# Asking for half of the output projection's weights earlier: one entry of an ordered list is moved

## The diff under test

In the written order, `load5` is moved from its place between `pv103` and `ao10` to a place between `pi01` and `xtr7`. No other entry changes its place relative to the others; the lines are only broken anew.

```diff
-    qa10 v20 ctr6 pg01 qr11 sq8 pim qr20 sc000 qa20 pi00 pi01 xtr7 pv000 xtr8 sc001 xs7 sc010 xs8 sq9 sc011 win00
+    qa10 v20 ctr6 pg01 qr11 sq8 pim qr20 sc000 qa20 pi00 pi01 load5 xtr7 pv000 xtr8 sc001 xs7 sc010 xs8 sq9 sc011
...
-    pg11 mean10 pv103 load5 ao10 v30 op000 win12 op001 win13 v22 mean11 pg10 qa21 pm10 sc112 xtr9 ssq0 op010 qr31
+    sc111 v31 pg11 mean10 pv103 ao10 v30 op000 win12 op001 win13 v22 mean11 pg10 qa21 pm10 sc112 xtr9 ssq0 op010
```

More of the change, by code:

```diff
@@ L52 @@
     xtr6 qa01 sq7 lat5 cn3 lat6 ctr3 ga10 cn4 ctr4 ga01 v01 load6 v12 cn5 qa11 ga00 qa00 qr10 ctr5 cn6 pg00 ga11
-    qa10 v20 ctr6 pg01 qr11 sq8 pim qr20 sc000 qa20 pi00 pi01 xtr7 pv000 xtr8 sc001 xs7 sc010 xs8 sq9 sc011 win00
-    pv001 v10 win01 v21 win02 mean00 qr21 v11 lat7 win03 lat8 pi10 sc100 pv010 xs9 ao00 pi11 mean01 ctr7 pv011 cn7
-    sc101 cn8 ctr8 sc102 ao01 pm00 ot0 sc103 pm01 sc110 qa30 win10 pv100 qa31 win11 pv101 qr30 pv102 y sc111 v31
-    pg11 mean10 pv103 load5 ao10 v30 op000 win12 op001 win13 v22 mean11 pg10 qa21 pm10 sc112 xtr9 ssq0 op010 qr31
-    op011 fin0 pm11 pv110 xs10 sq10 xtr10 v32 sc113 ssq1 pv111 fin1"""
+    qa10 v20 ctr6 pg01 qr11 sq8 pim qr20 sc000 qa20 pi00 pi01 load5 xtr7 pv000 xtr8 sc001 xs7 sc010 xs8 sq9 sc011
+    win00 pv001 v10 win01 v21 win02 mean00 qr21 v11 lat7 win03 lat8 pi10 sc100 pv010 xs9 ao00 pi11 mean01 ctr7
+    pv011 cn7 sc101 cn8 ctr8 sc102 ao01 pm00 ot0 sc103 pm01 sc110 qa30 win10 pv100 qa31 win11 pv101 qr30 pv102 y
+    sc111 v31 pg11 mean10 pv103 ao10 v30 op000 win12 op001 win13 v22 mean11 pg10 qa21 pm10 sc112 xtr9 ssq0 op010
+    qr31 op011 fin0 pm11 pv110 xs10 sq10 xtr10 v32 sc113 ssq1 pv111 fin1"""
 HOT = {
```

## The program it belongs to

```python
u = rmsnorm(h, norm_g) @ w_in           # split: pool_in, pool_gate, c_q, c_kv, k_r, attn_gate
pool_out = silu(pool_gate) * pool_mixer(pool_in, pool_w, pool_scale)
q = rmsnorm(c_q, q_norm_g) @ w_q_b      # 4 heads, rotary part beside it
kv = rmsnorm(c_kv, kv_norm_g) @ w_kv_b
attn_out = silu(attn_gate) * mla_attention(...)      # block-causal by chunks of 64
mix = concatenate([pool_out, attn_out], axis=-1) @ w_out       # w_out is 1024 x 1024
return rmsnorm(h + mix, final_norm_g)   # meta tokens dropped
```

## Baseline

| what | value |
|---|---|
| time, median of 3 | 343.0 us (342.93 to 343.67) |
| the profiled execution's own time | 342.06 us |
| its span, slowest core (core 1) | 340.5 us |
| spans of cores 0 to 7 | 338.9, 340.5, 336.9, 339.7, 339.1, 337.3, 337.3, 338.9 us |
| TensorE matmuls, busy on core 1 | 317.5 us (93%) |
| TensorE idle just before an L567 matmul, released by the transfer of w_out | 3.7 us on core 1, 2.8 on core 0, none on cores 2, 5 and 6 |
| granted TensorE clock, core 1, 92 to 97 us | 0.73 of full speed |
| eight L567 matmuls later in core 1's chain of waits (99.92 us) | 1.73 us |
| DMA engines, mean busy, core 1, slice 59.6 to 68.1 us and the two after it | 0.3, 0.8, 0.9 |
| TensorE busy, core 1, 88.2 to 92 us | 0.13 of 3.80 us |
| w_out requests, q0 (software-driven queue) | 4 of 512 KB, median 12.5 us to landing |

### One profiled run, no edit

One profiled execution on the slowest core, in us unless ns is written; L12 is line 12 of the kernel. 1 busy time (PEld: TensorE's weight loads), 2 busy tenths in 40 slices (PEclk: granted clock), 3 DMA queues, 4 the chain that ended last, 5 costly groups with the idle time before them and its releaser, 6 DMA issues.

```text
span 340.5 us, 8055 instructions; the slowest of 8 cores (336.9 to 340.5 us)
## 1 busy us (share of the span) xinstructions
PE 317.5 (93%) x2378; PEld 200.5 (59%) x2378; DVE 215.9 (63%) x464; ACT 202.9 (60%) x430; POOL 62.4 (18%) x129
## 2 busy tenths in 40 slices
PE   5898799989499999999999999999999999999990
PEld 2354356847356755766676656856677656865650
DVE  1338726799578689767876687465674466056735
ACT  2676763676334684487447756566657557675624
POOL 5554840125002130012001200020000000000002
PEclk9999899999899999999999999999999999999997
DMA  6999999389925935481345041420035002500113
GB/s 137 190 245 193 208 228 185 89 168 242 203 56 179 246 89 154 142 196 21 94 132 163 2 95 64 156 62 2 1 126 156 0 2 85 134 2 1 61 65 123
DMA packets 29227, 39.99 MB, mean 117 GB/s; under 512 B 19553, under 2 KB 20081, under 8 KB 29186
## 3 DMA queue, kind: packets, MB, share of 16 engines
q1 hardware_dynamic: 26594, 31.87, 33.8%
q0 software_dynamic: 2448, 7.08, 13.3%
q10 hardware_dynamic: 144, 0.52, 0.5%
HBM read 33.70 MB, written 8.39 MB: 124 GB/s over the span
## 4 chain that ended last, share of the span: by engine, by line
PE 81%; DMA 5%; ACT 4%; issue 3%; POOL 3%; DVE 2%; DVEq 0%; ACTq 0%; SPq 0%; POOLq 0%
PE bank L625 17%; PE bank L532 15%; PE bank L567 15%; PE bank L645 8%; PE bank L514 8%; PE bank L456 6%; DMA wo<-w_o 4%; PE bank L485 2%; PE bank L496 2%; PE bank L590 2%; DMA xt<-meta 1%; PE bank L425 1%; PE bank L507 1%; ACT sq L683 1%; PE bank L542 1%
## 5 line engine op out<-in xcount | busy, mean ns | idle before, releaser
L758 ACT ACTIVATE pTb<-bank 128x512 bf16<-128x512 f32 x128 | 74.9, 597 | 35.2 <-PE bank L625 32.5
L625 PE MATMUL bank<-qr,keys 128*128 128x512 bf16 (+1 forms) x160 | 54.6, 357 | 0.0
L625 PE MATMUL bank<-qa,keys 128*128 128x512 bf16 (+1 forms) x160 | 54.5, 357 | 0.0
L645 PEld LDWEIGHTS bank<-Vaug,pTb 128*128 128x128 bf16 x512 | 38.6, 98 | 21.2
L645 PE MATMUL bank<-Vaug,pTb 128*128 128x129 bf16 x512 | 48.3, 220 | 0.0
L1037 POOL TENSOR_SCALAR stat<-stat 128x1 f32<-128x1 f32 (+1 forms) x31 | 7.3, 234 | 207.3 <-DVE junk L1015 159.6
L977 DVE TENSOR_TENSOR y<-bank,y 128x512 f32<-128x512 f32 x28 | 19.3, 689 | 23.6 <-PE bank L567 23.6
L567 PE MATMUL bank<-wo,poT 128*128 128x512 bf16 x112 | 29.6, 388 | 3.7 <-DMA wo<-w_o 3.7
L532 PE MATMUL bank<-xnT,wpg 128*128 128x256 bf16 x256 | 29.6, 273 | 0.7 <-DVE qa L868 0.7
L514 PE MATMUL bank<-wag,xnT 128*128 128x512 bf16 x128 | 30.2, 379 | 0.0
L532 PE MATMUL bank<-xnT,wpi 128*128 128x256 bf16 x256 | 29.9, 273 | 0.0
(11 more groups left out here) (121 smaller groups left out, 521.6 us busy)
## 6 DMA issues: line engine op xcount, KB each, us to landing
xt<-x SPq DMA_DIRECT2D x15, 512.0 KB, 7.6
y<-x SPq DMA_DIRECT2D x14, 512.0 KB, 4.2
out<-y SPq DMA_DIRECT2D x14, 512.0 KB, 2.9
rot<-rot_t SPq DMA_DIRECT2D x8, 384.0 KB, 5.0
wo<-w_o POOLq DMA_DIRECT2D x4, 512.0 KB, 12.5
wag<-w_ag POOLq DMA_DIRECT2D x2, 512.0 KB, 8.9
wpg<-w_pg POOLq DMA_DIRECT2D x2, 512.0 KB, 11.1
wpi<-w_pi POOLq DMA_DIRECT2D x2, 512.0 KB, 14.4
```

The lines of the kernel that those rows point to most:

```text
L625: ins = e.matmul(s_bank(st)[:, cols], lhsT=keys[:, half, which], rhs=of(q), start=(half == 0 and k == 0), stop=(half == 1), skip_group_che ...
L645: ins = e.matmul(o_ap(p, hp, h, i, 0, 129), lhsT=pt[:, 256 * h + 128 * i:256 * h + 128 * i + 128], rhs=Vaug[:, m, 2 * hp + h, 0:129], star ...
L758: e.activation(out=pt[:, :], in_=s[:, 0:512], func=AF.Exp, scale=SCALE).then_inc(s_ex, 1)
```

## Forecast, written ahead of the run

Core 1, the slowest, was taken as TensorE-bound until its w_out wait: 340.5 - 5.2 + 1.5 = 336.8 us. Core 2, rising from 336.9 to 338.4, becomes slowest, so 343.0 falls by 2.1 to 340.9 us, range 338.8 to 344.0.

## Measured

The kernel now needs 0.98% more time.

Asking for the first half of w_out earlier made the kernel slower: 346.04 us, median of 4 runs (344.85 to 346.13), against 342.97 us (342.05 to 343.67) for the kernel before. The ratio is 1.0098 with a 95% interval of 1.0062 to 1.0133. The mean span of all cores over these four runs is 342.0 us; over the 31 runs of the kernel before that were taken beside the experiments it is 338.0 us. So it is not only the slowest core that lost: on the profiled executions all eight spans grew, core 1 from 340.5 to 344.4 us and core 2, which had no wait for w_out to lose, from 336.9 to 343.0.

What follows compares the result with a forecast made beforehand.

Steps and rivals of the forecast that it cites:

- the wait of 3.7 us for w_out at the output projection: On core 1, TensorE's idle time before the first L567 matmuls; predicted to go, as w_out lands near 77 even at 13 us.
- the clock loss behind it: Sixteen output-projection matmuls on core 1 take 4.96 us at clock 0.73; 3.5 expected without late landing, counted as 1.5 us.
- w_out would slow the two transposes: The xnT transposing DMAs meet w_out and land at 73 to 75 instead of 70 to 72; TensorE wants tile-7 latents at 72.00.
- a wait of 1.5 us: New TensorE wait at the tile-7 latents, for the xnT transposes, about 1.5 us on every core.
- the sum: Span arithmetic: core 1 340.5 - 5.2 + 1.5 = 336.8 us; core 2 from 336.9 to about 338.4.
- The gain: Late landing of w_out at core 1's output projection costs 3.7 + 1.5 = 5.2 us, which the change would save.
- The case against the forecast: w_out takes 13 us, xnT lands near 77, TensorE idles 5 us at 72, losing clock: 345 us; slower overall given 0.21.

## Review

### Why the prediction was wrong

The main cause of the slower time is that the early request put w_out's packets ahead of the two transposing DMAs that the next latent projections need. Those transposes took 9.9 us instead of 3.3 to land on core 1, TensorE waited 4.92 us for them (3.2 to 4.9 us on the eight cores), and the granted clock fell to 0.50 behind that wait, so that the 16 latent matmuls took 5.2 us instead of 3.2 (5.0 to 6.1 on the eight cores). On core 2, which had no wait for w_out to save, wait and clock were 5.7 us, and its span grew by 6.1. The cause is shown from both sides. With the same request held back until the transposes had gone, the kernel took 343.16 us, as much as before (ratio 1.0008). With the request at the early place and these two tiles transposed on TensorE it took 340.97 us, faster than before (ratio 0.996).

Point by point:

- That the wait of 3.7 us for w_out at the output projection and the clock loss behind it would go was right. The data landed near 75 us, some 20 us before the first use, and those 16 matmuls start without a wait.
- That w_out would slow the two transposes was right in kind. The step that failed is its size. The prediction took w_out's shortest landings, about 8 us, and put the transposes at 73 to 75 us with a wait of 1.5 us. w_out took 8.7 and 10.8 us for its two requests, the first transpose landed at 76.67 us, and the wait was 4.92. The nearest row pointed higher: on core 1 of the kernel before, the two `aoT` transposes had taken 9.0 to 10.0 us beside the same transfer, and the moved collision cost about that, 9.9. That the two agree so closely is in part luck: on the eight cores the `aoT` transposes had taken 4.0 to 10.0 us, those for `xnT` took 8.2 to 10.5 after the change.
- The clock was counted where the wait was taken away and left out where a wait was put in. It cost 2.0 us at the latents (16 matmuls, 5.2 us for 3.2), on top of the wait; what it gave back at the output projection was 1.28 us (4.79 us from the first of those matmuls to the next work, and 3.51 after). Wait and clock together are 6.9 us, against 1.5 in the sum.
- The gain was sized on one core of one execution. Core 1 waited 3.7 us for w_out, but three of the eight cores of that execution did not wait for w_out or `aoT` at all, and the mean of the eight is 1.5 us. The price is paid on every core. With tiles 7 and 8 transposed on TensorE, so that there are no transposes to hit, asking early was worth 1.7 us (342.67 to 340.97), not 5.2, and only in part because of w_out: there, with the request late, TensorE waited 0.6 us in the mean of the cores for w_out or `aoT`, and 1.1 us for VectorE, whose operation ran slowly beside GpSimd.
- The case against the forecast, w_out taking its time, TensorE idle for 5 us and losing clock on all cores, is what happened. It was named with 345 us and given too small a chance; 346.04 was measured.

What stays open is the rule by which the DMA engines choose. In the 4 us from 67 to 71 on core 1 they served 173 packets of w_out and none of the transposes, whose issue had begun at 66.8 and 69.0; with the queues quiet, the first packets of such a transpose moved little more than 1 us after its issue began (66.86 us, first packets after 68.0). Other stretches look like turns, packet by packet. In the kernel before, from 86 to 88 us on core 1, w_out (q0) and the `aoT` transposes (q1) were served about as many packets each, and the packets of the transposes are far smaller (queue: packets, MB, share):

```profile
q0 software_dynamic: 91, 0.34, 94.1%
q1 hardware_dynamic: 86, 0.02, 7.6%
```

With the request held back until the transposes had gone, w_out and plain loads shared the engines in the same way, 254 packets to 267 from 78 to 88 us on core 5. The Trainium skill, in "DMA: Bandwidth & Descriptors", section "Queues, rings and completion order", says that each engine goes round the queues that have work, one packet at a time. These two stretches agree with it; the 4 us without a packet of the transposes do not show it. Neither is it simply the order of the requests: two of those plain loads were asked for at 73.65 and 75.30 us, after both requests for w_out (71.75 and 72.4). Why a transpose starts so late beside w_out, no run here tells.

### What to carry to other kernels

A transfer moved earlier is not free because the DMA engines have little to do there: look at which small transfers will be asked for while it runs and who waits for those, and price them with the landing times that such transfers show beside a large one, here 9 to 10 us instead of 3 on core 1. Add the clock to every new wait of TensorE, not only to the waits that go. A wait on the slowest core of one execution is not the gain: the 3.7 us of core 1 were 1.5 in the mean of the eight cores, while the new wait, 3.2 to 4.9 us, was met by all of them.

### What was not expected of the hardware

SyncE was held up as well: issuing the second `xnT` transpose took 5.75 us instead of 1.3 on core 1 while w_out was moving (4.4 to 6.1 us on the eight cores), so that the input tiles asked for next left at 74.84 us instead of 69.95.

With only one of the two requests moved, a wait of TensorE of only 1.05 us on top of 1.40 us shortly before was followed by the slow clock: the 16 matmuls took 4.87 us, nearly as much as after a wait of 4.92. Even that wait is not needed: with tiles 7 and 8 transposed on TensorE, the same matmuls took 4.87 us on four of the eight cores with the request early and on one with it late, and 3.19 on the others, all of them after two idle times of 1.4 to 1.6 and 0.2 to 0.5 us. What decides between the two is not shown.

VectorE was slow beside GpSimd: with those two tiles transposed on TensorE and the request late, one VectorE operation took 2.18 us on core 2 instead of 0.48 while GpSimd issued the requests for w_out and then scaled 128x1024 values, and TensorE waited 1.1 us for its result. Beside the start of the scaling alone, with the request early, the same operation took 1.20 us on three cores.
